# A two-block network on one core: the second block's attention with its softmax, transposes and score matmuls in another order

### What does this kernel compute?

```python
# each unit u: queries q, keys k (256 x 64, 32 or 96), values v (256 x 64)
s = einsum('bqd,bkd->bqk', q, k) * scale          # 256 x 256 logits
s = s - slope * |q_pos - k_pos| (+ window mask)   # units 0 to 11 only
p = softmax(s, axis=-1)                           # units 0 to 3 with a sink logit
o = einsum('bqk,bkd->bqd', p, v)
# units 4 to 11 are pairs: out = o(first) - lambda * o(second), then an RMS norm
# the 16 results, concatenated, go through a 1024 x 1024 output projection
```

### What does the change do?

The second block's attention gets queue loops of its own. ScalarE issues the exponentials of unit u+1 before the copy of unit u. TensorE issues the transposes of unit u before the values of unit u-1, the work of `between(u)` and the logits, which are now made for units up to four ahead; the five or six matmuls on zeros before the first transposes are gone. VectorE makes the logits' bias and maxima two units ahead and takes the reciprocal of the sums in between them; the sums have four buffers in place of two. The two transposes `group(3)` and `group(4)` move from units 6 and 7 to units 2 and 3, and the latent projections move back by two units each.

```diff
         den = small[:, 76:80].rearrange("p (b t) -> p b t", b=2)
+        den4 = small[:, 168:176].rearrange("p (b t) -> p b t", b=4)
...
-        AHEAD2 = {0: (0, 1), 1: (2, 3), 3: (4, 5), 5: (6, 7), 7: (8, 9), 9: (10, 11), 11: (12, 13), 13: (14, 15), 15: (16,),
-                  16: (17,), 17: (18,), 18: (19,)}
+        FIRST2 = (0, 1)
+        AHEAD2 = {0: (2, 3), 1: (4, 5), 3: (6, 7), 5: (8, 9), 7: (10, 11), 9: (12, 13), 11: (14, 15),
+                  **{u: (u + 4,) for u in range(12, 16)}}
...
                     if u == 2:
+                        pe.wait_ge(t_out, tb + 8)
+                        pe.wait_ge(rope_ok, l * 2 + 1)
+                        group(3, 7)
+                    if u == 3:
+                        pe.wait_ge(t_out, tb + 9)
+                        group(4, 6)
+                    if u == 4:
                         pe.wait_ge(d_land[s], landed)
-                        pe.wait_ge(t_out, tb + 9)
+                        pe.wait_ge(t_out, tb + 10)
                         queries(0, 7)
...
-                pe_units(pe, units2, lg2, l * UNITS2 + UNITS1, after_first, old=1, between=between, keep=MIX_KEEP,
-                         ready=before_scores, drain=lambda: pe_out_first(pe, run2(l, 1), tb))
+                pe_heads(pe, units2, lg2, l * UNITS2 + UNITS1, between, before_scores, lambda: pe_out_first(pe, run2(l, 1), tb))
...
-                act_units(act, units2, lg2, l * UNITS2 + UNITS1, old=1, between=between, behind=behind)
+                act_heads(act, units2, lg2, l * UNITS2 + UNITS1, between, behind)
...
-                dve_units(dve, st, units2, lg2, l * UNITS2 + UNITS1, old=1, between=between, behind=behind, after_first=evacs[2])
+                dve_heads(dve, st, units2, lg2, l * UNITS2 + UNITS1, between, behind, evacs[2])
...
                 pool.wait_ge(rope_ok, l * 2 + 1)
-                pool.wait_ge(c_a, l * 2 + 2)
                 for i in range(NT):
+                    pool.wait_ge(c_a, l * 2 + i + 1)
...
+        def pe_heads(pe, units, lg, n0, between, ready, drain):
+
+            def scores(heads):
+                for v in heads:
+                    ready(v)
+                    after = units[v].after
+                    if after is not None:
+                        pe.wait_ge(ex_ok if units[after].bias is None else lg_ok, n0 + after + 1)
+                pe_scores(pe, [units[v] for v in heads])
+
+            def values(u):
+                pe.wait_ge(o_ok, n0 + u - 1)
+                pe_values(pe, u, n0 + u, units[u], 0)
+
+            for u in range(len(units)):
+                if u == 0:
+                    pe.wait_ge(ex_ok, n0)
+                    between(0)
+                    scores(AHEAD2[0])
+                pe.wait_ge(pt_ok, n0 + u - 1)
+                pe_probs_T(pe, u, n0 + u, lg, 0)
+                if u >= 1:
+                    values(u - 1)
+                    between(u)
+                    if u in AHEAD2:
+                        scores(AHEAD2[u])
+            drain()
+            values(len(units) - 1)
+
+        def act_heads(act, units, lg, n0, between, behind):
+
+            def exponentials(u):
+                unit, n, b = units[u], n0 + u, u % 2
+                act.wait_ge(lg_ok, n + 1)
+                act.wait_ge(o_ok, n - 3)
+                act.wait_ge(pt_ps, n - 1)
+                for i in range(NT):
+                    if unit.bias is None:
+                        src, dst, scale = bank[unit.bank][:, i * S:(i + 1) * S], lg[:, b, i, 0:S], unit.scale
+                    else:
+                        src = dst = lg[:, b, i, 0:S + (unit.sink is not None)]
+                        scale = 1.0
+                    ins = act.activation(dst, src, ACT.Exp, bias=nmax[:, b, i:i + 1], scale=scale,
+                                         accum_out=den4[:, u % 4, i:i + 1])
+                ins.then_inc(ex_ok, 1)
+
+            exponentials(0)
+            for u in range(len(units)):
+                n, b = n0 + u, u % 2
+                if u + 1 < len(units):
+                    exponentials(u + 1)
+                act.wait_ge(pt_ps, n + 1)
+                act.wait_ge(pv_ps, n - 1)
+                act.activation(pT_at[:, b].rearrange("p t s -> p (t s)"), bank[2 + b][:], ACT.Copy).then_inc(pt_ok, 1)
+                behind(u)
+                between(u)
+
+        def dve_heads(dve, st, units, lg, n0, between, behind, after_first):
+
+            def inverse(u):
+                dve.wait_ge(ex_ok, n0 + u + 1)
+                st.then(dve.reciprocal(rden[:, u % 2], den4[:, u % 4]))
+
+            def logits(u, inside=None):
+                unit, n, b = units[u], n0 + u, u % 2
+                dve.wait_ge(sc_ps, n + 1)
+                dve.wait_ge(ex_ok, n - 1)
+                src = bank[unit.bank][:].rearrange("p (i s) -> p i s", i=NT)
+                if unit.bias is not None:
+                    dve.wait_ge(pt_ps, n - 1)
+                    w = S + (unit.sink is not None)
+                    st.then(dve.scalar_tensor_tensor(lg[:, b, :, 0:S], src, unit.scale, unit.bias, ALU.mult, ALU.add))
+                    if unit.sink is not None:
+                        st.then(dve.tensor_copy(lg[:, b, :, S:w], unit.sink.unsqueeze(1).to_broadcast([P, NT, 1])))
+                    src = lg[:, b, :, 0:w]
+                if inside is not None:
+                    inverse(inside)
+                if unit.bias is not None:
+                    st.sync()
+                dve.tensor_reduce(nmax[:, b], src, X, ALU.max, negate=True).then_inc(lg_ok, 1)
+
+            def output(u):
+                unit, n, b = units[u], n0 + u, u % 2
+                if unit.half == 1:
+                    st.sync()
+                    st.then(dve.tensor_scalar(nrd[:, b], rden[:, b], nlam[:, 0:1], None, ALU.mult))
+                dve.wait_ge(pv_ps, n + 1)
+                st.sync()
+                src = bank[4 + b][:, 0:NT * unit.dv].rearrange("p (i d) -> p i d", i=NT)
+                if unit.half == 1:
+                    dve.wait_ge(o_ok, n)
+                    for i in range(NT):
+                        ins = dve.scalar_tensor_tensor(unit.out[:, i], src[:, i], nrd[:, b, i:i + 1], unit.out[:, i],
+                                                       ALU.mult, ALU.add)
+                        if i < NT - 1:
+                            st.then(ins)
+                else:
+                    ins = dve.tensor_tensor(unit.out, src, bc(rden[:, b], unit.dv), ALU.mult)
+                ins.then_inc(o_ok, 1)
+
+            logits(0)
+            after_first()
+            logits(1)
+            between(0)
+            logits(2)
+            for u in range(1, len(units)):
+                if u + 2 < len(units):
+                    logits(u + 2, u - 1)
+                else:
+                    inverse(u - 1)
+                between(u)
+                output(u - 1)
+                behind(u)
+            inverse(len(units) - 1)
+            output(len(units) - 1)
 
         def ret_rows(h, blk):
             r = 64 * (h % 2)
```

More of the change, by code:

```diff
@@ L1623, in scores_first @@
                     pe.wait_ge(ex_ok, l * UNITS2 + UNITS1)
-                    pe_scores(pe, [units2[v] for v in AHEAD2[0]])
+                    pe_scores(pe, [units2[v] for v in FIRST2])
                 pe_part(pe, run2(l, 0), 0, xTh2, xl, 0, tb, None, (ROWED.index(l * 3), l * 3))
@@ L1641, in between @@
                     if u == 2:
+                        pe.wait_ge(t_out, tb + 8)
[5 more added lines that the diff above has]
+                    if u == 4:
                         pe.wait_ge(d_land[s], landed)
-                        pe.wait_ge(t_out, tb + 9)
+                        pe.wait_ge(t_out, tb + 10)
                         queries(0, 7)
-                    if u == 3:
+                    if u == 5:
+                        pe.wait_ge(t_out, tb + 11)
                         queries(1, 6)
-                    if u == 4:
+                    if u == 6:
                         pe.wait_ge(c_a, l * 2 + 1)
                         keys_values(0, 7)
-                    if u == 5:
+                    if u == 7:
                         pe.wait_ge(c_a, l * 2 + 2)
                         keys_values(1, 6)
-                    if u == 6:
+                    if u == 8:
                         pe.wait_ge(kv_ok, l * 2 + 1)
-                        pe.wait_ge(rope_ok, l * 2 + 1)
-                        group(3, 7)
-                    if u == 7:
+                        pe.wait_ge(rope_ok, l * 2 + 2)
+                    if u == 9:
                         pe.wait_ge(kv_ok, l * 2 + 2)
-                        group(4, 6)
-                    if u == 8:
-                        pe.wait_ge(rope_ok, l * 2 + 2)
                     if 8 <= u < 12:
@@ L1685, in before_scores @@
                         pe.wait_ge(t_out, tb + QK_READY[u])
-                after_first = {u: ahead for u, ahead in AHEAD2.items() if u > 0}
```

(15 more changed lines are left out.)

### Where does the old version spend its time?

How to read it: one execution, slowest core, us unless ns; L and a number is a source line. 1 busy time by engine, 2 the same in 40 slices (tenths; PEclk the granted TensorE clock), 3 DMA queues, 4 the chain that set the end, 5 groups by cost and what they waited for, 6 DMA issues and landing times.

```text
span 1747.2 us, 27047 instructions
## 1 busy us (share of the span) xinstructions
PE 1596.4 (91%) x10486; PEld 1220.4 (70%) x10497; DVE 955.6 (55%) x1493; ACT 621.2 (36%) x961; POOL 217.8 (12%) x241
## 2 busy tenths in 40 slices
PE   9999999777766676999999999999999999999998
PEld 6788985333323332788887778888888887788886
DVE  5665543111101110667776767767776866677767
ACT  5455431100000000434443653344434443553332
POOL 0232110000000000100105331001110123411000
PEclk9999999878779987999999999999999999999999
DMA  9514589999999999965455055533854535055511
GB/s 395 196 59 154 188 318 381 426 426 427 425 427 426 425 426 427 386 226 180 168 193 193 1 210 201 190 108 133 315 195 169 205 132 193 26 220 192 196 41 49
DMA packets 61100, 421.47 MB, mean 241 GB/s; under 512 B 7024, under 2 KB 16080, under 8 KB 17360
## 3 DMA queue, kind: packets, MB, share of 16 engines
q1 hardware_dynamic: 59280, 409.13, 59.6%
q10 hardware_dynamic: 1728, 11.03, 1.7%
HBM read 419.08 MB, written 1.05 MB: 240 GB/s over the span
## 4 chain that ended last, share of the span: by engine, by line
PE 66%; DMA 13%; SPq 9%; DVE 5%; issue 4%; ACT 2%; POOL 2%; DVEq 0%; ACTq 0%; POOLq 0%
PE bank L1162 17%; PE bank L1205 12%; DMA ring<-in_we 11%; SPq L2049 9%; PE bank L1164 9%; PE bank L2200 6%; PE bank L2129 4%; PE bank L2226 2%; PE bank L1545 2%; DMA ring<-in_wf 2%; PE bank L683 2%; PE bank L1192 1%; PE bank L1183 1%; PE bank L1151 1%; PE bank L2364 1%
## 5 line engine op out<-in xcount | busy, mean ns | idle before, releaser
L1162 PE MATMUL bank<-xhl,whu 128*128 128x512 f32 x1280 | 451.8, 396 | 0.0
L1164 PE MATMUL bank<-xhl,wlu 128*128 128x256 f32 x1280 | 357.5, 279 | 0.0
L1162 PEld LDWEIGHTS bank<-xhl,whu 128*128 128x128 f32 x1280 | 240.3, 188 | 57.8
L1164 PEld LDWEIGHTS bank<-xhl,wlu 128*128 128x128 f32 x1280 | 241.2, 188 | 3.3
L979 DVE TENSOR_TENSOR wlu<-ring,whu 128x2048 fp32r<-128x2048 f32 x84 | 192.5, 2292 | 43.9 <-ACT whu L974 43.9
L974 ACT ACTIVATE whu<-ring 128x2048 fp32r (+1 forms) x88 | 167.2, 1902 | 3.5 <-DMA ring<-in_wf 3.5
L979 DVE TENSOR_TENSOR wld<-ring,whd 128x1024 fp32r<-128x1024 f32 x80 | 98.6, 1233 | 113.4 <-ACT whd L974 113.4
L683 PE MATMUL bank<-ring,xg 128*32 128x256 f32 x1424 | 107.7, 444 | 32.6 <-DMA ring<-in_we 32.6
L974 ACT ACTIVATE whd<-ring 128x1024 fp32r (+1 forms) x80 | 84.8, 1060 | 128.5 <-PE bank L1205 128.5
L1272 ACT ACTIVATE sg<-sg 128x256 f32<-128x256 f32 x80 | 33.5, 418 | 265.8 <-DVE sg L1351 265.8
L2200 PE MATMUL bank<-ring_r,xTh 128*128 128x512 f32 x384 | 109.8, 397 | 4.5 <-DVE ring_r L514 2.4
(11 more groups left out here) (349 smaller groups left out, 2776.8 us busy)
## 6 DMA issues: line engine op xcount, KB each, us to landing
ring<-in_we SPq DMA_DIRECT2D x141, 1024.0 KB, 26.9
ring<-in_wf SPq DMA_DIRECT2D x88, 1536.0 KB, 6.5
ring<-in_w SPq DMA_DIRECT2D x52, 1024.0 KB, 5.1
more<-in_we SPq DMA_DIRECT2D x51, 1024.0 KB, 25.7
ring<-in_w SPq DMA_DIRECT2D x32, 256.0 KB, 3.6
ln<-in_ln ACTq DMA_DIRECT2D x6, 1024.0 KB, 6.2
bias<-in_bias ACTq DMA_DIRECT2D x2, 2048.0 KB, 9.9
bias<-in_bias SPq DMA_DIRECT2D x1, 2048.0 KB, 20.5
```

The lines of the kernel that those rows point to most:

```text
L1162: pe.matmul(into[:].rearrange("p (a s) -> p a s", a=2), whu[p][:, cols], xhl[:, :, k], start=(k == 0), stop=False, skip_group_check=True)
L1164: ins = pe.matmul(into[:, 0:S], wlu[p][:, cols], xh[:, k], start=False, stop=(k == KD - 1), skip_group_check=True)
```

### What were the times without the change?

| | before |
|---|---|
| median of 3 runs | 1746.55 us (1746.33 to 1748.29) |
| the profiled execution: time, span | 1749.0 us, 1747.2 us |
| busy share of the span: TensorE, VectorE, ScalarE, GpSimd | 91%, 55%, 36%, 12% |
| TensorE busy in 940 to 980, 980 to 1020 us (layer 0's attention) | 38.61, 37.21 of 40 us |
| VectorE busy in the same | 27.18, 23.97 us |
| ScalarE busy in the same | 18.86, 22.25 us |
| granted TensorE clock in the same | 1.00, 1.00 |

### What was predicted before the run?

The prediction took ScalarE's order to set the pace, with neither TensorE nor ScalarE full. Gains of 1, 0.5 and 2.8 us make 4.3 us a layer, 8.6 us for two, less 0.6 us: 1738.5 us, range 1733 to 1746 us.

### Faster or slower?

The edit hardly moved the run time (+0.18%).

The changed kernel takes 1750.17 us (median of 19 runs, 1748.18 to 1756.08), the kernel before 1747.53 us in the same series (19 runs, 1746.11 to 1749.52). The ratio is 1.0018, 95% interval [1.0012, 1.0024]: slower by about 0.2%, where 0.5% faster was forecast.

A forecast was written before the change was run, and what follows sets the result against it.

The forecast's parts named there:

- ScalarE's wait for the transposes is what the change removes: In each attention unit, about 2.9 us long, ScalarE idles 0.81 us for transposes; the next unit's exponentials now fill it.
- I count 1 us in units 0 to 11, and 0.5 us for the zeros: Per layer, 1 us gained in units 0 to 11 despite new short waits, about 0.5 us from dropped matmuls on zeros.
- VectorE is nearly full in units 0 to 11: In units 0 to 11 VectorE has bias and maxima to do, waiting only 5.4 us before its twelve bias additions.
- About 2.8 us less in units 12 to 19: Transposes of unit 12 to those of unit 19: about 15 us for seven units in place of 17.8 us.
- The weight split: GpSimd's last split, ending some 3 us before its product is due, moves forward only partly; 0.6 us taken off in all.
- The way to the other side: New ties hold up VectorE in units 0 to 11, weight split eats late gain: about 1752 us; slower by over 0.2%: 0.08.
- The sum: Gains of units 0 to 11, zeros and units 12 to 19 together: 4.3 us a layer, 8.6 us for two.

### Why was the prediction wrong?

**Main cause.** In units 0 to 11 the new order makes the logits of a pair of units, u+3 and u+4, in TensorE's turn u, while VectorE is still at the bias and maxima of unit u+2, whose PSUM bank the pair needs. TensorE stops for VectorE there, and VectorE then stops for the logits and transposes that stand behind them in TensorE's queue. In layer 0 TensorE waits 5.5 us before logits for maxima, where the kernel before waited 0.0 us. With only the pairs moved, one unit later and right behind the transposes, that wait was 1.5 us, layer 0's stage (attention and output projection) took 86.18 us in place of 88.62 us, and the kernel 1743.72 us, faster than before (ratio 0.9977 [0.9968, 0.9987]) in place of slower (1.0018).

**Step: ScalarE's wait for the transposes is what the change removes.** The wait was read rightly, but it was no loss by itself. With ScalarE's new order alone in the kernel before, the time rose to 1751.01 us (ratio 1.0016 [1.0007, 1.0026]). The exponentials of unit u+1 were not ready when the wait began, because VectorE's maxima came later; put first, they only held up a copy that was ready, and the values waited 4.6 us for copies in place of 2.1 us. In the changed kernel ScalarE's wait for transposes did fall, from 18.4 to 7.3 us, but its wait for the maxima of units 0 to 11 rose from 2.3 to 10.1 us.

**Step: I count 1 us in units 0 to 11, and 0.5 us for the zeros.** This is the step that failed. The 1.5 us were to be gained there; layer 0 reached the transposes of unit 12 after 43.43 us in place of 41.28 us, 2.15 us later. The zeros' own worth was sized well: leaving them out of the kernel before shortened the stage by 0.63 and 0.64 us in the two layers. The prediction had seen that logits would be tied to maxima, and called the waits short. They were 0.86 to 1.48 us each: 5.5 us in five waits. Nor was there 1 us to gain: with the pairs one unit later unit 12 came after 40.99 us, still 0.35 us behind the kernel before without zeros (40.64 us).

**Step: VectorE is nearly full in units 0 to 11.** It was not the bound. In the kernel before it was busy 29.11 of 36.30 us there (953.00 to 989.30 us); the 5.4 us are the wait ahead of one group of instructions, not all that it had to spare. In the changed kernel it waited 8.9 us before the same twelve bias additions. Since moving the pairs recovered 2.44 and 2.50 us in the two layers with the same VectorE work, it had room.

**Step: About 2.8 us less in units 12 to 19.** The distance from the transposes of unit 12 to those of unit 19 fell from 17.77 to 14.50 us, 3.27 us, close to the forecast. But the end mark was the wrong one. The change also puts the values of unit 18 and four output transposes behind the last transposes, so to the first product of the output projection only 1.88 us were gained (18.14 to 16.26 us). That gain does not come from ScalarE's order by itself, which alone made the stretch longer, 19.38 us. It needs the new places of TensorE's and VectorE's work; no run takes them apart.

**The weight split** on GpSimd, for which 0.6 us were taken off, cost nothing that the trace shows: the product that needs it had no idle entry. It was close: the split ended 0.13 us ahead of the product, 2.67 us before.

**The way to the other side** was named and is what happened, in kind: VectorE and TensorE tied to each other in units 0 to 11. Its price, 0.5 us per unit for ten units, is 5 us a layer, near the 5.5 us of waits in layer 0. As a sum it does not come out: two layers give 10 us, and 1746.5 us and 10 us are 1756.5 us, not about 1752 us. The late gain was not eaten, so the loss stayed smaller than either. All that was slower by over 0.2% had a chance of 8 in 100, and the measured 0.18% lies just inside the band within 0.2%, which had 18 in 100.

**Not foreseen at all**: in layer 1 the granted clock fell from 1.00 to 0.50 behind TensorE's pauses. In the same trace the two layers are in step until then and 1.38 us apart afterwards, so the fall cost about 1.4 us. With matmuls on zeros put into the pauses the clock stayed at 1.00 in the one trace, and layer 1's stage took 88.58 us in place of 90.00 us. That the zeros kept it up is not shown by one trace of each.

**The sum**, for layer 0, where the clock stayed at 1.00: leaving out the zeros gives 0.64 us. Up to unit 12 the new order costs 2.79 us (43.43 against 40.64 us), of which 2.44 us go when the pairs move and 0.35 us stay open. From unit 12 to the output projection it gives 1.88 us, and the rest of the stage is 0.15 us longer. That makes 0.42 us more, where 4.3 us less were forecast. With the pairs one unit later the stage was 2.02 us shorter than in the kernel before, under half of the forecast, so the forecast was too high apart from the main cause as well.

For both layers the traces give 1.93 us more, about 1.4 us of it the clock's fall. The 19 runs of each kernel differ by 2.6 us in the median. The 0.7 us more is in no trace; the changed kernel's profiled run, at 1748.64 us, was one of its fastest, and whether others had more clock falls stays open.

### What carries over to other kernels?

When a queue waits, ask whether what would be put in its place is ready at that time; if not, the new order moves the wait onto something that was ready. When work is issued further ahead, list for each early instruction the buffer it needs and who frees it: one turn too early couples two in-order queues, and each then waits for the other (here TensorE waited five times in the stage). Measure a gain to a mark behind which the same work is left in both orders, not to the last instruction of one kind.

### What did the runs show of the hardware?

The granted clock fell to the lower level though TensorE never paused long. In the rows of the changed kernel ahead of the fall the longest wait of a matmul was 1.15 us, with TensorE busy 1.24 of 2 us. It fell in layer 1 only: layer 0 has the same pause of 1.15 us at 957.44 us, with TensorE busy 1.24 of 2 us from 955.05 to 957.05 us, and stayed at 1.00. It also fell in layer 1 of the kernel with the logits one unit later, whose longest wait there was 1.02 us, and did not in the one with a third buffer for the biased logits, whose longest wait there was 1.02 us too. So these pauses can be followed by a fall and need not be; what decides, no run shows.

The logits of two units with 64 rows each take 1.06 us from start to next start, so 0.53 us a unit, while one unit with 96 rows takes 0.86 to 0.92 us. The Trainium skill, page "TensorE: Matmul & The Clock Gate", section "Part 3: Packing small matmuls — row/col tiling", says that small matmuls on different tiles of the array run at the same time; these durations agree. The first block issues such logits singly: in the kernel before, four matmuls with 64 rows start at 97.23 us and four more of the same shape at 98.20 us. So four take 0.97 us by themselves (1.06 us at 93.80 us), and eight in a pair no more than 1.06 us.
